# Layer norm of a convolution block: mean removed in the spectrum, variance as token columns

**Profile.** How to read it: one execution, slowest core, us unless ns; L and a number is a source line. 1 busy time by engine, 2 the same in 40 slices (tenths; PEclk the granted TensorE clock), 3 DMA queues, 4 the chain that set the end, 5 groups by cost and what they waited for, 6 DMA issues and landing times.

```text
span 919.8 us, 12498 instructions
## 1 busy us (share of the span) xinstructions
PE 888.2 (97%) x4399; PEld 699.9 (76%) x4399; DVE 713.0 (78%) x1056; ACT 471.9 (51%) x790; POOL 135.4 (15%) x202
## 2 busy tenths in 40 slices
PE   4999999999999999999989999999999999999997
PEld 1787766777888888778767888888877887877885
DVE  1597798788768768889788778678699898877585
ACT  2553258564444444473285434434445876545762
POOL 0100130315000120032211220020001210001000
PEclk9899999999999999999999999999999999999999
DMA  9997761479998898757736898898876555794101
GB/s 348 363 399 290 261 235 40 164 244 339 400 337 272 305 331 279 242 189 240 246 136 229 303 349 296 273 336 295 286 249 217 173 182 207 246 386 161 55 24 47
DMA packets 121325, 229.37 MB, mean 249 GB/s; under 512 B 8699, under 2 KB 64734, under 8 KB 121274
## 3 DMA queue, kind: packets, MB, share of 16 engines
q1 hardware_dynamic: 94800, 141.38, 43.7%
q0 software_dynamic: 24304, 86.49, 26.7%
q10 hardware_dynamic: 2170, 0.84, 0.3%
HBM read 227.60 MB, written 1.08 MB: 249 GB/s over the span
## 4 chain that ended last, share of the span: by engine, by line
PE 77%; DVE 13%; issue 4%; ACT 4%; DMA 2%; SPq 0%; POOL 0%; DVEq 0%; ACTq 0%
PE bank L2262 22%; PE bank L2264 21%; PE bank L2263 21%; DVE w_lo L1366 2%; DVE job_sum L1383 1%; PE bank L2939 1%; DMA w_land<-ada_w_dram 1%; DVE mx L1668 1%; PE bank L2336 1%; PE bank L2714 1%; DVE x L1445 1%; PE bank L2389 1%; ACT xfull L1154 1%; PE bank L2302 1%; DVE tmp L1444 1%
## 5 line engine op out<-in xcount | busy, mean ns | idle before, releaser
L2262 PE MATMUL bank<-w_hi,xT_hi 128*128 128x512 f32 x780 | 312.8, 401 | 4.8 <-DVE xT_lo L1514 2.2
L2264 PE MATMUL bank<-w_hi,xT_lo 128*128 128x512 f32 x780 | 304.5, 390 | 0.0
L2263 PE MATMUL bank<-w_lo,xT_hi 128*128 128x512 f32 x780 | 304.0, 390 | 0.0
L1366 DVE TENSOR_TENSOR w_lo<-w_land,w_hi 128x2048 fp32r<-128x2048 f32 x107 | 246.0, 2304 | 67.3 <-ACT w_hi L743 67.1
L743 ACT ACTIVATE w_hi<-w_land 128x2048 fp32r<-128x2048 f32 x107 | 204.7, 1916 | 93.8 <-PE bank L2264 92.9
L2262 PEld LDWEIGHTS bank<-w_hi,xT_hi 128*128 128x128 f32 x780 | 146.7, 188 | 41.7 <-issue 6.3
L2264 PEld LDWEIGHTS bank<-w_hi,xT_lo 128*128 128x128 f32 x780 | 146.4, 188 | 31.6
L2263 PEld LDWEIGHTS bank<-w_lo,xT_hi 128*128 128x128 f32 x780 | 146.8, 188 | 27.6
L1383 DVE SCALAR_TENSOR_TENSOR job_sum<-a_land,silu_c,job_sum 128x1024 f32<-128x1024 f32 x112 | 144.5, 1290 | 6.5 <-DMA a_land<-ada_w_dram 2.4
L2262 PE MATMUL bank<-w_hi,hT_hi 128*128 128x512 f32 x164 | 64.9, 396 | 0.5 <-DVE w_lo L1366 0.5
L572 POOL DMA_DIRECT2D a_land<-ada_w_dram x40 | 29.0, 726 | 242.4 <-DVE job_sum L1383 212.6
(11 more groups left out here) (381 smaller groups left out, 1159.7 us busy)
## 6 DMA issues: line engine op xcount, KB each, us to landing
w_land<-ffn_w_dram SPq DMA_DIRECT2D x132, 512.0 KB, 5.5
a_land<-ada_w_dram POOLq DMA_DIRECT2D x40, 1024.0 KB, 6.0
a_land<-mod_w_dram POOLq DMA_DIRECT2D x24, 1024.0 KB, 5.7
w_land<-od_pw_w_dram SPq DMA_DIRECT2D x24, 512.0 KB, 4.6
w_land<-ev_w_in_dram SPq DMA_DIRECT2D x20, 512.0 KB, 11.2
w_land<-ada_w_dram SPq DMA_DIRECT2D x16, 512.0 KB, 11.4
a_land<-kv_mod_w_dram POOLq DMA_DIRECT2D x8, 1024.0 KB, 6.7
w_land<-rg_w_in_dram SPq DMA_DIRECT2D x16, 512.0 KB, 5.9
```

The lines of the kernel that those rows point to most:

```text
L1366: dve.tensor_tensor(w_lo[PLACE[u]][:, :], w_land[n % N_LAND][:, :], w_hi[PLACE[u]][:, :].bitcast(F32), ALU.subtract).then_inc(s_lo, 1)
L2262: pe.matmul(dst, hi, whi, start=start, stop=False)
L2263: pe.matmul(dst, hi, wlo, start=False, stop=False)
L2264: return pe.matmul(dst, lo, whi, start=False, stop=stop)
```

**Timings so far.**

| | before |
|---|---|
| time, median of 3 runs | 919.52 us (919.44 to 920.06) |
| profiled execution, its own time | 921.5 us |
| profiled execution, span | 919.8 us |
| mean granted TensorE clock | 0.994 |
| PE busy | 888.2 us, 97% of the span |
| DVE busy | 713.0 us, 78% |
| ACT busy | 471.9 us, 51% |
| PE's share of the chain that ended last | 77% |

**Computes.**

```python
def conformer_conv(h, pw1_w, pw1_b, dw_w, dw_b, ln_g, ln_b, pw2_w, pw2_b):
    a, g = jnp.split(h @ pw1_w + pw1_b, 2, axis=-1)
    u = a * jax.nn.sigmoid(g)
    u = depthwise_conv(u, dw_w) + dw_b          # 31 taps, per channel
    u = jax.nn.silu(layernorm(u, ln_g, ln_b))
    return u @ pw2_w + pw2_b

def layernorm(x, g, b):
    mu = jnp.mean(x, axis=-1, keepdims=True)
    xc = x - mu
    y = xc * lax.rsqrt(jnp.mean(xc * xc, axis=-1, keepdims=True) + EPS)
    return y * g + b
```

**Modification.** The mean is now taken off before the last products: it is subtracted, with a factor -1/1024 that is read from one spare row (row 9 of each group of 32), from the moving operand `back[:, 2]` of `from_few`, whose weights hold a one in that row. So the banks come out centred. ACT squares six of the eight blocks right out of the banks with the bias added, DVE does the other two; DVE copies the blocks to memory between. The sums of squares take the squares as weights and one column of ones as moving operand, so the variance stands as one column for each of the two token tiles, tokens on partitions. Root and reciprocal act on 128x2; each column scales an identity to a diagonal, and a product of ones with that diagonal spreads it over the partitions again.

```diff
--- before.py
+++ after.py
@@ -163,6 +163,10 @@
 
 
 LN_DVE_HI = (2, 5, 8, 11, 14)
+
+SPARE_ROW = 9
+LN_SQUARES = [(0, "ln_sq", 1), (1, "ln_sq", 2), (2, "ln_sq", 3), (6, "ln_xc", 3), (3, "ln_sq", 4), (7, "ln_xc", 4),
+              (4, "ln_sq", 5), (5, "ln_sq", 6)]
 STEPS = [("n_x", {**FIRST_HALF, "tr": KT, "full": 4, "hi": 4, "lo": 4}),
          ("n_ctx", {**FIRST_HALF, "tr": KT, "act_full": 4, "hi": 4, "lo": 4}),
          ("n_x2", {"tr": KT, "full": 4, "hi": 4, "lo": 4}), ("n_ctx2", {"tr": KT, "act_full": 4, "hi": 4, "lo": 4}),
@@ -344,7 +348,7 @@
         spec = place("spec", [P, 4, 512], BIG + 17 * KB)
         few_spec = place("few_spec", [P, 512], BIG + 25 * KB)
         taps = place("taps", [P, D], BIG + 27 * KB)
-        mean = place("mean", [P, S], BIG + 27 * KB)
+        rln_diag = place("rln_diag", [P, NT, P], BIG + 27 * KB)
         rln = place("rln", [P, S], BIG + 28 * KB)
         pw1_bias = place("pw1_bias", [P, 4, 512], BIG + 31 * KB)
         csq = place("csq", [P, KT, S], BIG + 31 * KB)
@@ -537,6 +541,10 @@
                 sp.dma_start(out[0, t * P:(t + 1) * P, cols], xn[:, t, cols]).then_inc(sem("stored"), 16)
             sp.wait_ge(sem("stored"), 16 * (len(pieces) + 1))
 
+
+        def conv_bank(k):
+
+            return bank[(6, 0, 1, 2)[k // 2]][:, 256 * (k % 2):256 * (k % 2) + 256]
 
         @block.gpsimd
         def _(pool):
@@ -1140,14 +1148,12 @@
             split_hi(BASE["pw2"] + 2)
             act.wait_ge(sem("filled"), 5)
             act.activation(rln[:, 0:1], eps_col[:, 0:1], ACT.Sqrt)
-            act.wait_ge(sem("ln_mean_mm"), 1)
-            act.activation(mean[:, :], bank[4][:, 0:S], ACT.Copy, scale=1.0 / D).then_inc(sem("ln_mean"), 1)
-            for k in range(KT):
-                act.wait_ge(sem("ln_xc"), k + 1)
-                act.activation(csq[:, k, :], conv[:, k, :], ACT.Square).then_inc(sem("ln_sq"), 1)
+            for k in range(6):
+                act.wait_ge(sem("conv_mm"), 5 + k // 2)
+                act.activation(csq[:, k, :], conv_bank(k), ACT.Square, bias=dw_bias[:, k:k + 1]).then_inc(sem("ln_sq"), 1)
             act.wait_ge(sem("ln_var_mm"), 1)
             act.wait_ge(sem("filled"), 5)
-            act.activation(rln[:, :], bank[5][:, 0:S], ACT.Sqrt, scale=1.0 / D, bias=eps_col[:, 0:1]).then_inc(sem("ln_std"), 1)
+            act.activation(z_sum[:, 14:14 + NT], bank[5][:, 0:NT], ACT.Sqrt, scale=1.0 / D, bias=eps_col[:, 0:1]).then_inc(sem("ln_std"), 1)
             for n in range(NT * KT):
                 k, cols = n % KT, slice(n // KT * P, n // KT * P + P)
                 act.wait_ge(sem("ln_norm"), n + 1)
@@ -1938,6 +1944,8 @@
             tile_operand("n_pw1", xfull, xT_hi, xT_lo, 6, AFTER_FFN, left, BASE["pw1"] + 2)
             series_terms((3, 1))
             series_ended()
+            link(dve.reduce_max(z_sum[:, 12:13], ident[:, :].rearrange("p (c r) -> p r c", c=4)[:, SPARE_ROW, :], AX_X))
+            link(dve.tensor_scalar(z_sum[:, 13:14], z_sum[:, 12:13], -1.0 / D, None, ALU.mult))
             dve.wait_ge(sem("conv_in"), 208)
 
             def glu(c):
@@ -1981,7 +1989,7 @@
                 dve.wait_ge(sem("conv_z"), 8)
                 dve.tensor_tensor(prod[:, :], bank[7][:, :], few_spec[:, :], ALU.mult).then_inc(sem("few_prod"), 1)
                 dve.wait_ge(sem("few_prod"), 1)
-                dve.scalar_tensor_tensor(out=few_z[:, :], in0=prod[:, 0:256], scalar=1.0, in1=prod[:, 256:512], op0=ALU.mult,
+                dve.scalar_tensor_tensor(out=few_z[:, :], in0=prod[:, 0:256], scalar=z_sum[:, 12:13], in1=prod[:, 256:512], op0=ALU.add,
                                          op1=ALU.add, accum_out=z_sum[:, 10:11]).then_inc(sem("conv_few_z"), 1)
 
             def mean_col(n):
@@ -2021,14 +2029,31 @@
             few_times_taps()
             dve.wait_ge(sem("conv_few_z"), 1)
             mean_col(2)
-            dve.wait_ge(sem("ln_mean"), 1)
+            dve.wait_ge(sem("ln_mean_mm"), 1)
+            dve.scalar_tensor_tensor(out=back[:, 2, :], in0=bank[4][:, 0:S], scalar=z_sum[:, 13:14], in1=back[:, 2, :],
+                                     op0=ALU.mult, op1=ALU.add).then_inc(sem("ln_mean"), 1)
+
+            def conv_block(k):
+
+                dve.tensor_scalar(conv[:, k, :], conv_bank(k), dw_bias[:, k:k + 1], None, ALU.add).then_inc(sem("ln_xc"), 1)
+
             dve.wait_ge(sem("x_bias"), 2 * NT)
-            for k in range(KT):
-                dve.wait_ge(sem("conv_mm"), 5 + k // 2)
-                dve.scalar_tensor_tensor(out=conv[:, k, :], in0=bank[(6, 0, 1, 2)[k // 2]][:, 256 * (k % 2):256 * (k % 2) + 256],
-                                         scalar=dw_bias[:, k:k + 1], in1=mean[:, :], op0=ALU.add,
-                                         op1=ALU.subtract).then_inc(sem("ln_xc"), 1)
+            dve.wait_ge(sem("conv_mm"), 8)
+            conv_block(6)
+            conv_block(7)
+            for k in (6, 7):
+                dve.wait_ge(sem("ln_xc"), k - 5)
+                dve.tensor_tensor(csq[:, k, :], conv[:, k, :], conv[:, k, :], ALU.mult).then_inc(sem("ln_xc"), 1)
+            for k in range(4):
+                dve.wait_ge(sem("ln_sq"), k // 2 * 2 + 2)
+                conv_block(k)
             dve.wait_ge(sem("ln_std"), 1)
+            link(dve.reciprocal(z_sum[:, 14:14 + NT], z_sum[:, 14:14 + NT]))
+            for t in range(NT):
+                dve.tensor_scalar(rln_diag[:, t, :], ident[:, :], z_sum[:, 14 + t:15 + t], None, ALU.mult).then_inc(sem("ln_mean_cols"), 1)
+            conv_block(4)
+            conv_block(5)
+            dve.wait_ge(sem("ln_xc"), 10)
 
             def ln_low(n):
 
@@ -2044,8 +2069,8 @@
             for n in range(NT * KT):
                 k, cols = n % KT, slice(n // KT * P, n // KT * P + P)
                 if k == 0:
-                    link(dve.reciprocal(rln[:, cols], rln[:, cols]))
-                dve.wait_ge(sem("ln_xc"), KT)
+                    dve.wait_ge(sem("ln_mean_mm"), 2 + n // KT)
+                    link(dve.tensor_copy(rln[:, cols], bank[4 + n // KT][:, 0:P]))
                 dve.tensor_tensor(csq[:, k, cols], conv[:, k, cols], rln[:, cols], ALU.mult).then_inc(sem("ln_norm"), 1)
                 if n >= 3:
                     ln_low(n - 3)
@@ -2870,17 +2895,46 @@
 
                 return bank[(6, 0, 1, 2)[c]][:, 256 * e:256 * e + 256]
 
-            def mean_sums():
-
+            def last_waves():
+
+                def way_back(e, z, b, start):
+                    cols = slice(256 * 3 + P * e, 256 * 3 + P * e + P)
+                    pe.matmul(wave_half(3, e), z[:, cols], back[:, b, :], start=start, stop=False)
+
+                def mean_sum(n):
+                    pe.wait_ge(sem("ln_mean_cols"), n + 1)
+                    return pe.matmul(bank[4][:, 0:S], mean_cols[:, n, :], back[:, n, :], start=n == 0, stop=n == 2)
+
+                pe.wait_ge(sem("conv_z"), 8)
+                pe.wait_ge(sem("pw1_ag"), 8)
+                way_back(0, z_re, 0, True)
+                way_back(0, z_im, 1, False)
                 pe.wait_ge(s_rows, rows_upto(9))
-                for n in range(3):
-                    pe.wait_ge(sem("ln_mean_cols"), n + 1)
-                    ins = pe.matmul(bank[4][:, 0:S], mean_cols[:, n, :], back[:, n, :], start=n == 0, stop=n == 2)
-                ins.then_inc(sem("ln_mean_mm"), 1)
+                mean_sum(0)
+                mean_sum(1)
+                way_back(1, z_re, 0, False)
+                mean_sum(2).then_inc(sem("ln_mean_mm"), 1)
+                way_back(1, z_im, 1, False)
+
+            def ln_sums():
+
+                for n, (k, name, count) in enumerate(LN_SQUARES):
+                    pe.wait_ge(sem(name), count)
+                    for t in range(NT):
+                        ins = pe.matmul(bank[5][:, t:t + 1], csq[:, k, t * P:t * P + P], ones[:, 0:1],
+                                        start=n == 0 and t == 0, stop=n == KT - 1 and t == NT - 1)
+                ins.then_inc(sem("ln_var_mm"), 1)
+
+            def ln_spread():
+
+                for t in range(NT):
+                    pe.wait_ge(sem("ln_mean_cols"), 4 + t)
+                    pe.matmul(bank[4 + t][:, 0:P], ones[:, :], rln_diag[:, t, :], start=True, stop=True).then_inc(sem("ln_mean_mm"), 1)
 
             def from_few():
 
                 pe.wait_ge(sem("conv_few_z"), 1)
+                pe.wait_ge(sem("ln_mean"), 1)
                 for e in range(2):
                     for c in range(4):
                         r = slice(32 * c, 32 * c + 32)
@@ -2913,14 +2967,11 @@
             job_sums(9)
             to_waves(3)
             to_few()
-            from_waves(3)
-            mean_sums()
+            last_waves()
             from_few()
-            for k in range(KT):
-                pe.wait_ge(sem("ln_sq"), k + 1)
-                ins = pe.matmul(bank[5][:, 0:S], ones[:, :], csq[:, k, :], start=k == 0, stop=k == KT - 1)
-            ins.then_inc(sem("ln_var_mm"), 1)
+            ln_sums()
```

(1 more changed line is left out.)

**Predicted.** No engine saturated; the PE, ACT and DVE hand-over chain counts until the first normalized tile, put at 465.65 against 465.86 us: 0.2 us gained, up to 1.2 if loads overlap better, 0.5 taken; 919.0 us, range 918.0 to 920.2.

**After the run.** About level: a run takes 0.32% more time than it did.

The change makes the kernel slower: 922.56 us (median of 6 runs, 922.35 to 924.74) against 919.51 us. The ratio is 1.0032, 95% interval 1.0021 to 1.0043, so about 3 us, between 1.9 and 4.0.

What follows compares the result with a forecast made beforehand.

Steps and rivals of the forecast that it cites:

- thirty-two loads at 0.107 us each: Sums of squares on PE: thirty-two one-column records, each with a full weight load, about 3.4 us, ending near 463.6 us.
- The rival named in the prediction: Sums: full-square loads don't overlap, near 0.19 us each, 6.1 us; kernel ends at 921.8 us; slower by over 0.2%: 0.08.
- 0.1 us from the reordered mean: Up to the end of the leftover products: same mean and leftover records in another order, 0.1 us gained.
- 0.5 us from squares read out of the banks: Ahead of the first square: ACT reads the bank itself without a DVE pass, so sums start about 0.5 us sooner.
- The pass that takes the mean off: Before the leftover products: new DVE pass over 128x256, claimed to be covered mostly by the product put between.
- The part behind the sums: Sums to first normalized tile: root 0.25 us, reciprocal 0.15, then diagonals, two block copies and spread copy, 1.6 together.
- what comes behind the first tile is hidden: After the first normalized tile: ACT's sixteen SiLU and split pairs run without a gap, hiding the second tile's reciprocal.

**Why the prediction was wrong.**

The prediction was 919.0 us, range 918.0 to 920.2, a gain of about 0.5 us. Measured: 922.56 us, a loss of 3 us. The terms as written add up to a first normalized tile at 465.5 us (460.1 + 3.4 + 0.25 + 0.15 + 1.6), 0.36 us earlier than before; the prediction wrote 465.65, and its 0.5 us is a choice between 0.2 and 1.2, not a sum.

**The cause.** The sums of squares were turned round: a full 128x128 block of squares is loaded as weights for each of 32 records, and one column of ones is streamed. In the traces of the change TensorE's granted clock falls from 1.00 to 0.50 within these sums and stays there for some seven to ten us, through the small product of the other job and the spread of the reciprocals, both on the path to the first normalized tile. With only the streamed columns raised from 1 to 128, everything else kept, the clock stayed at 1.00, the sums took 3.85 us instead of 4.58 (5.87 in a second trace of the change), and the stage, the time from the start of the last products back to the first normalized tile, fell from 12.75 (14.03) to 11.19 us; before the change it is 10.73. So the clock took 1.6 of the stage's 2.0 us of loss in one trace and 2.8 of 3.3 us in the other: 0.7 and 2.0 us in the sums, 0.8 us behind them in both. The kernel's time went the same way, 921.45 us against 920.18 beside it (ratio 1.0013, where the change has 1.0032 and 1.0034). With the variance part alone put into the kernel before, it took 923.46 us against 920.18 (ratio 1.0045); with only the mean and square parts of the change it stood level (0.9997).

**The step that failed: thirty-two loads at 0.107 us each, "about 3.4 us".** The price was read from transposes that ran at full clock, and it was carried over as if the clock were given. The size itself was not far off: where the clock stayed full to their end, 32 one-column records took 3.73 us, 0.117 each with the first waits for squares; inside the sums 21 records fit into 2 us at full clock, about 0.10 each. But the change altered what the engine does for several us on end, from 256 streamed columns a record to one, and the sum had no term for what the granted clock does then. At half clock 11 records fit into 2 us, about 0.18 each. Nor had the sum a term for the other job's small product and the spread products on TensorE. At full clock they run beside the root, the diagonals and two block copies and end ahead of these; at half clock they take 1.82 and 0.74 us and end last. The busy share could not have told: PE is busy 2.00 of 2.00 us in the slice where the clock falls.

The Trainium skill, in TensorE: Matmul & The Clock Gate, section "Part 1: The HAM clock gate", says that the clock has two levels and is set by how busy the engine has recently been. The traces agree on the two levels, 1.00 and 0.50. The same page of the Trainium skill, in section "HAM oscillation — how this bites in real kernels", gives its abstract rule by idle gaps of the engine; by it the sums, which leave no gap behind their first record, would have kept the clock, and here the measurement decides otherwise. For the loads the same page of the Trainium skill, in section "LDWEIGHTS (loading the stationary operand)", gives the number of columns over 1.2 GHz, by which 128 columns are estimated at 107 ns; the 0.10 to 0.117 us a record at full clock is near that, and the 0.18 us a record at half clock is not.

**The rival named in the prediction.** It had the sums at 6.1 us because loads would not overlap, and the end at 921.8 us. That the size came near is luck, since the mechanism is another: at full clock the loads do overlap (32 loads of 192 ns fit into 3.65 us), and part of the loss stands behind the sums, where the job's 16 records took 1.82 us, against 0.97 at full clock.

**The first part of the chain: 0.1 us from the reordered mean and 0.5 us from squares read out of the banks.** With the variance part left as before, they together brought the sums forward by 0.28 us (5.48 to 5.20 us behind the last products back). The pass that takes the mean off was thought to be covered by the product put beside it; it stands on the path, 0.49 us and 0.14 us until PE starts behind it, so the leftover products began 3.54 us after the stage's start instead of 3.29. That gave back half of the 0.52 us that a DVE pass had taken ahead of the first square.

**The part behind the sums.** Forecast at 2.05 us from the end of the sums to the first tile, measured at 2.15 us with 128 columns and the clock at full, against 1.51 before. At full clock this term was right; in the two traces of the change it is 2.97 us, because the products on TensorE end last there. As sized, it is a loss that only shorter sums could have repaid, and 0.80 us of it is the copying of two blocks. With these copies put ahead of the root, and 128 columns streamed, the stage came to 10.86 us and the kernel level with before (0.9998).

**What followed the stage.** The prediction said that what comes behind the first tile is hidden. That holds: from that tile to the end of the span it is 453.7 to 453.9 us in all seven traces, so the saved second reciprocal brought nothing.

**What to carry to other kernels.**

When a product is turned round so that few columns stream behind each full weight load, count what the engine's clock may do, and look at the granted clock in the slices, not only at the busy share. Where loads set the pace, streaming wide costs next to nothing: the sums took 3.85 us with 128 columns and the clock kept, 3.73 to 5.87 us with one column, as early or late as the clock fell. How few columns would still keep the clock was not tried. And a saving ahead of a chain of hand-overs is worth what is left when the hand-overs added behind it are paid; here that was nothing even at full clock.

**What the runs showed of the hardware that was not expected.**

- A TensorE that the profile shows as fully busy can still lose its clock: 0.55 in the slice from 462 to 464 us with PE and its weight loads each busy 2.00 of 2.00 us, as they are in the slice before. In the second trace of the change, where the clock fell 1.3 us behind the first sum, PE had been busy for only 1.49 of the 2.00 us of that slice.
- Where the fall came differed from run to run of one kernel. It fell near 460 us in one trace of the change and past 462 in the other, and with the variance part alone only as the sums ended; the sums took 5.87, 4.58 and 3.73 us accordingly. So the loss in the stage differs too: 3.3, 2.0 and 1.2 us.
- Weight loads, too, slow with the granted clock: a full load of the sums took 192 ns in the median in the traces with 128 columns, at full clock, and 333 ns in the second trace of the change, where half clock held for most of them; the 32 records took 3.84 and 3.85 us there and 5.87 us here.
